# Moving a hidden head projection, six output products and nine score calls a few rows earlier in a hand-written order

## The chip, the cores and the metric

One core of a Trainium2 chip runs the whole kernel. The time is device microseconds of one execution, from start to end; the number given is the median of three runs. Five engines work side by side, each through its own instructions in order: PE (TensorE, matrix products), DVE (VectorE), ACT (ScalarE), POOL (GpSimd) and SP (SyncE, which here only starts transfers). They meet through semaphores.

## The reference

Two blocks, one after the other, on 512 tokens of width 1024 in f32. The first block is a pair of convolution mixers and a PEER layer: each token picks 16 of 16384 experts in each of 8 heads, and an expert is one row of `u` (a dot product with the token) and one of `v` (added with a weight).

```python
hn = rms_norm(h, norm_mix_g[l]); proj = hn @ w_in[l]
xv, bg, cg, ga, gg = jnp.split(proj, splits, axis=-1)
y_sc = short_conv_mixer(xv, bg, cg, sc_conv_w[l])          # 3 taps
y_cf = conformer_conv_mixer(ga, gg, cf_conv_w[l], ...)     # 31 taps, layer norm, silu
h = h + jnp.concatenate([rms_norm(y_sc, ...), rms_norm(y_cf, ...)], -1) @ w_out[l]
hn = rms_norm(h, norm_ffn_g[l])
# PEER: q = hn @ w_q; scores against sub_keys; top 16 of 16 x 16 sums per head
u_sel = jnp.take(u, idx, axis=0)
act = jax.nn.gelu(jnp.einsum("chkd,cd->chk", u_sel, xc))
v_sel = jnp.take(v, idx, axis=0)
h = h + jnp.einsum("chk,chkd->cd", act * gates, v_sel)
```

The second block is a feed-forward layer, two kinds of attention, and a second feed-forward layer.

## The kernel before

The 512 tokens are four tiles of 128. Tile 0 goes through the mixers first and alone, then the expert loop starts on it. The loop has 512 steps, called rows here: tile 0 is rows 0 to 127, tile 1 rows 128 to 255, and so on; a head's 16 experts are 16 rows. In each row POOL gathers one expert pair (`u` and `v`, 128 x 2048 f32, 1 MB) into one of seven buffers (`pair_54` to `pair_60`), DVE takes the dot product (`dot`, L2009), ACT makes the weight and spreads it on a small diagonal (`weigh`, `diag`, L2101), and for rows under 256 PE adds two rows' `v` at a time (`add_pair`, at odd rows: `add_pair(18)` stands at row 19). POOL may gather row i only when row i - 7 has been used (`row_used`), so it runs seven rows ahead and no more.

All else of the first block is hung between these rows by hand. On each engine a few "strands" are walked by the row number: a strand yields the row at which its next piece is due (`Paced.until(i)`), and the piece is put behind the work of row i. A row number is therefore not a time. It fixes what stands in front of what on one engine; a piece that has to wait holds up all that stands behind it there.

- PE strands: `pieces` are the input products of tiles 1 to 3 (`PIECE_ROWS`, inputs `xt_rest`); `heads` are the query products of tile 0, heads 2 to 7 (`Q_ROW`, L139; `head_q`, inputs `ht`, then `head_S` four rows later); `later` has the last output products (`y_out("ycf", ...)`, inputs `yt_rest`), the mean squares and the turning of normed rows (`turned_rows("hn", ...)`, inputs `hn`); `calls` are query products and scores of tiles 1 to 3 (`CALL_ROW`).
- ACT: at `VAR + 9`, row 83, `gained` scales `yt_rest` (semaphore `y_gained`, which each `y_out` awaits); `row_squared` and `row_turned` (which fills `ht`) stand at rows 95 to 114. DVE has `y_mean`, `y_added`, `mean_of`, `row_out` at rows 92 to 107, POOL the rates at 97 to 110. DVE also copies lists that PE has permuted: `lists_back(2, 0)` at row 23, `lists_back(6, 0)` at row 87; PE's `permute` for them stand at rows 20 and 84.
- Weights come through a ring of three buffers (`raw_49`, `raw_50`, `raw_51`). SP starts chunk i when the last user of chunk i - 3 is done (`through`, `ENDS`). The order is wq2, sc0, sc1, sc2, wq3, sc3, bg0, ...; so wq3, the weights of head 3, goes into the buffer of sc0. The last user of sc0 is input piece 9, whose second half is PE's at row 19 (`PIECE_ROWS` has (17, 19) for it).

Later, from row 264 on, the second block of tiles 0 and 1 is paced in the same way, and after the loop tiles 2 and 3 go through it.

Of the kernel before, what the change touches and what calls it, by code (L numbers as in the profile page):

```python
# [7 lines left out]
P = 128  # L8
# [96 lines left out]
def clock(row):  # L105
# [4 lines left out]
    for n, us in PACE:  # L110
        if left <= n:
# [24 lines left out]
PIECES = [(name, c, j) for name, n in (("cf", 4), ("sc", 4), ("bg", 2)) for c in range(n) for j in range(2)]  # L136
PIECE_ROWS = [(1, 3), (3, 5), (7, 9), (11, 13), (15, 17), (17, 19), (21, 21), (25, 27), (27, 29), (31, 31), (33, 35), (35, 37),
              (41, 43), (43, 45), (47, 47), (49, 51)]
Q_ROW = {2: 5, 3: 23, 4: 37, 5: 53, 6: 62, 7: 76}  # L139
SC_SQUARES, SC_OUT = 59, [61, 63, 65, 67, 71, 73]  # L140
MEAN, VAR = 70, 74
CALLS = [(0, 1, 2), (1, 1, NT), (2, 1, NT), (0, 2, NT)] + [(h, 1, NT) for h in range(3, 8)]
CALL_ROW = [106, 116, 126, 136, 146, 156, 166, 176, 186]
CALL_OF = {(h, t): c for c, (h, a, b) in enumerate(CALLS) for t in range(a, b)}


# [179 lines left out]
def program(nc, x, meta, wts, uv, rows, cols, pos, ident, tri, mask, out):  # L326
    with ExitStack() as ctx:
# [333 lines left out]
        def products(e):  # L661
# [209 lines left out]
            def later():  # L871

                yield MEAN
                e.wait_ge(taps_done, 8)
                colsum("mean", 1, [YTR[:, 4 + ct, :] for ct in range(4)], REST)
                yield VAR
                e.wait_ge(sq_wide, 10)
                colsum("var", 1, wide_var, REST)
                for t in range(1, NT):
                    for h in range(2):  # L880
                        yield 82 + 4 * t + 2 * h
                        e.wait_ge(y_hi, 16)
                        y_out("ycf", 2 * t + h, ring_weights(("wout", 1 + 2 * h), 4), lambda k: YTR[:, k, (t - 1) * P:t * P], 4)
                    e.wait_ge(sq_wide, 10 + t)
                    mean_squares("mc", t, [wide_ms[t - 1]])
                for t, due in ((1, 100), (2, 104), (3, 110)):
                    yield due
                    turned_rows("hn", "hn", t, HN[t])
                for j in range(2):
                    yield 112 + 2 * j  # L890
                    doubled(1, j)

            def calls():
# [4 lines left out]
            def call(c):  # L898

                h, a, b_ = CALLS[c]  # L900
                n = (b_ - a) * P
                yield CALL_ROW[c]
                for t in range(a, b_):
                    taken(e, "hn", 2 * t)
                    taken(e, "hn", 2 * t + 1)
                w = ring_weights(("wr", h), 8)
                for s in range(2):
                    o, done = fresh("q3", 2 * c + s)
                    for kt in range(8):
                        if kt % 4 == 0:  # L910
                            yield CALL_ROW[c] + (4 * s + kt // 2 if n > P else 0)
                        ins = mm(o[:, 0:n].rearrange("p (t n) -> p t n", n=P), w[:, kt, s * P:(s + 1) * P], HT[:, a:b_, kt, :],
                                 kt == 0, kt == 7)
                    ins.then_inc(done, 1)
                yield CALL_ROW[c] + (8 if n > P else 2)
                for s in range(2):
                    taken(e, "q3", 2 * c + s)
                    o, done = fresh("S3", 2 * c + s)
                    for t in range(b_ - a):
                        ins = mm(o[:, t * P:(t + 1) * P], QT[c % 2][:, s, t * P:(t + 1) * P], kv_[:, 2 * h + s, :], True, True)  # L920
                    ins.then_inc(done, 1)
# [329 lines left out]
        def vector(e):  # L1251
# [654 lines left out]
            def later():  # L1906

                yield MEAN + 3
                centred(1, YTR[:, 4:8, :], REST)
                yield VAR + 3  # L1910
                variance(1, rstdr, REST)
                yield VAR + 6
                spread(1, YTR[:, 4:8, :], rstdr, REST)
                for stage, t, due in (("m", 1, 92), ("y", 1, 94), ("m", 2, 96), ("s", 1, 97), ("y", 2, 98), ("r", 1, 99),
                                      ("m", 3, 100), ("s", 2, 101), ("y", 3, 102), ("r", 2, 103), ("s", 3, 105), ("r", 3, 107)):
                    yield due
                    if stage == "m":
                        y_mean("mc", t, 4 + t, 5 + t)
                    elif stage == "y":
                        y_added(t)  # L1920
                    elif stage == "s":
                        mean_of("hn", t)
                    else:
                        row_out(t)
# [163 lines left out]
            c = NORMS["1B"] + 1  # L2088
# [8 lines left out]
        def scalar(e):  # L2097
# [92 lines left out]
            def gained(dst, gname, ct):  # L2190
                act(dst, dst, ACT.Copy, scale=col(gname, ct)).then_inc(y_hi, 1)
# [357 lines left out]
            def row_squared(t):  # L2549
                for h in range(2):  # L2550
                    taken(e, "ycf", 2 * t + h)
                squared("hn", t, resid[:, t, :], HN[t])
# [14 lines left out]
            def call(c):  # L2567

                h, a, b_ = CALLS[c]
                n = (b_ - a) * P  # L2570
                for s in range(2):
                    yield CALL_ROW[c] + (4 + 4 * s if n > P else 1)
                    o, out_ = filled(e, "q3", 2 * c + s)
                    act(QT[c % 2][:, s, 0:n], o[:, 0:n], ACT.Copy).then_inc(out_, 1)
                for s in range(2):
                    yield CALL_ROW[c] + (9 + s if n > P else 3)
                    o, out_ = filled(e, "S3", 2 * c + s)
                    act(S[:, a:b_, 2 * h + s, :], o[:, 0:n].rearrange("p (t n) -> p t n", t=b_ - a), ACT.Copy).then_inc(out_, 1)

# [8 lines left out]
            def rest():  # L2588

                for ct, due in ((1, 0), (2, 9), (3, 17)):  # L2590
                    yield due
                    rest_gate(ct)
                    yield due + 3
                    rest_tap(ct)
                for ct, due in enumerate((21, 26, 33, 39)):
                    yield due
                    rest_xv(ct)
                    yield (25, 33, 37, 43)[ct]
                    rest_sc_tap(ct)
                yield 57  # L2600
                for ct in range(4):
                    taken(e, "R", 16 + ct)
                for t in range(3):
                    yield 57 + t // 2
                    act(wide_ms[t].rearrange("p (c n) -> p c n", c=4), cubed(YTR[:, 0:4, :], t), ACT.Square).then_inc(sq_wide, 1)
                e.wait_ge(sq_wide, 6)
                for ct in range(4):
                    yield 59 + ct // 2
                    gained(YTR[:, ct, :], "g_sc", ct)
                yield MEAN + 4  # L2610
                taken(e, "mean", 1)
                filled(e, "ms", 1)
                for ct in range(4):
                    act(wide_var[ct], YTR[:, 4 + ct, :], ACT.Square).then_inc(sq_wide, 1)
                yield VAR + 4
                taken(e, "var", 1)
                act(rstdr, rstdr, ACT.Sqrt).then_inc(rt_wide, 1)
                yield VAR + 7
                e.wait_ge(nrm, 2)
                filled(e, "var", 1)  # L2620
                for ct in range(4):
                    act(YTR[:, 4 + ct, :], YTR[:, 4 + ct, :], ACT.Silu, scale=col("ln_g", ct), bias=col("ln_b", ct)).then_inc(silu_cf, 1)
                yield VAR + 8
                e.wait_ge(silu_cf, 8)
                for t in range(3):
                    act(wide_ms[t].rearrange("p (c n) -> p c n", c=4), cubed(YTR[:, 4:8, :], t), ACT.Square).then_inc(sq_wide, 1)
                yield VAR + 9
                e.wait_ge(sq_wide, 13)
                for ct in range(4):
                    gained(YTR[:, 4 + ct, :], "g_cf", ct)  # L2630
                yield 95
                row_squared(1)
                yield 99
                row_squared(2)
                yield 103
                row_turned(1)
                row_squared(3)
                yield 108
                row_turned(2)
                yield 114  # L2640
                row_turned(3)
                yield 115
                doubled(1)

            def calls():
# [84 lines left out]
        def pool(e):  # L2730
# [64 lines left out]
            def rest():  # L2795

                yield 70
                y_rate("ms", 1, 1, 4)
                for stage, t, due in (("m", 1, 97), ("m", 2, 101), ("s", 1, 102), ("m", 3, 105), ("s", 2, 106), ("s", 3, 110)):
                    yield due  # L2800
                    if stage == "m":
                        y_rate("mc", t, 4 + t, 5 + t)
                    else:
                        rate("hn", t)
# [162 lines left out]
```

## Time and profile before

| | |
|---|---|
| median of 3 runs | 2395.28 us (2392.64 to 2398.1) |
| the profiled execution | 2395.28 us, of which its span is 2393.5 us |
| PE busy | 2046.8 us (86%) |
| DVE busy | 1767.5 us (74%) |
| ACT busy | 1174.0 us (49%) |
| POOL busy | 732.3 us (31%) |
| bytes moved | 777.72 MB, 325 GB/s on average |

What lies between the span and the time is 1.8 us. Busy shares are means over stages with different limits: the stages that matter here are rows 19 to 31 (about 180 to 220 us from the start of the span) and rows 80 to 112 (about 370 to 470 us). An arrow behind a row of the trace names who ended the engine's idle time before it.

### The profile page before, as it was taken

Reading aid. Unit: us, or ns where it says so; the run is one execution under the profiler, and the core shown is the slowest. Engines: PE = TensorE matmul, PEld = TensorE weight load, DVE = VectorE, ACT = ScalarE, POOL = GpSimd, SP = SyncE. Lnnn points to the kernel's source line nnn. Section 1 sums busy time; section 2 is a strip of 40 time slices with the busy share of each in tenths; the row PEclk is TensorE's granted clock in tenths of the full one; section 3 lists DMA queues with packets and bytes.
Section 4 is the critical chain, followed back from the end, with each engine's and each line's share of the span. In section 5 each row is a group of like instructions: output and inputs, shape, how many; then the busy total and the mean of one; then the engine's idle time right before and its main releaser. Section 6 shows DMA issues by size and latency. Waiting matters only on the chain. (4 is left out here: it accounts for less than half of the span.)

```text
span 2393.5 us, 29684 instructions
## 1 busy us (share of the span) xinstructions
PE 2046.8 (86%) x9896; PEld 1418.7 (59%) x9896; DVE 1767.5 (74%) x3454; ACT 1174.0 (49%) x3850; POOL 732.3 (31%) x637
## 2 busy tenths in 40 slices
PE   8899897887975567999675688799989999999999
PEld 7444443333431126874343565588549978898997
DVE  6489976766778878888899978766675646756564
ACT  4355556665665563433455654433344435444443
POOL 0134433453444453233365643433310001100000
PEclk9999988898997688999885798899999999999999
DMA  9199999999999998999999999999976544224553
GB/s 361 38 399 421 417 362 364 398 395 408 414 420 390 388 401 340 397 421 420 362 406 358 380 417 418 400 417 421 420 299 204 184 165 145 89 89 159 194 177 140
DMA packets 109767, 777.72 MB, mean 325 GB/s; under 512 B 12320, under 2 KB 13088, under 8 KB 16688
## 3 DMA queue, kind: packets, MB, share of 16 engines
q0 software_dynamic: 73728, 536.90, 55.4%
q1 hardware_dynamic: 35888, 238.93, 26.2%
q8 instruction: 79, 1.29, 0.2%
q14 instruction: 72, 0.59, 0.1%
HBM read 773.69 MB, written 2.10 MB: 324 GB/s over the span
## 5 line engine op out<-in xcount | busy, mean ns | idle before, releaser
L2101 ACT ACTIVATE smalls<-smalls 128x1 f32<-128x1 f32 (+1 forms) x2058 | 541.3, 287 | 718.2 <-DVE smalls L2009 700.3
L2829 POOL DMA_INDIRECT pair<-in_uv,idx x512 | 613.2, 1198 | 913.3 <-DVE resid L1265 496.4
L663 PE MATMUL bank<-pair,diag 128*64 128x512 f32 (+1 forms) x1056 | 317.8, 718 | 135.9 <-ACT diag L2101 135.7
L2009 DVE CUSTOM_DVE_ANT_0 pair<-pair,hd 128x1024 f32<-128x1024 f32 x256 | 311.5, 1220 | 139.5 <-DMA pair<-in_uv,idx 138.5
L663 PE MATMUL bank<-ft,raw 128*128 128x256 f32 x1664 | 370.6, 385 | 17.6 <-DVE ft L1259 17.6
L663 PEld LDWEIGHTS bank<-ft,raw 128*128 128x128 f32 x1664 | 321.3, 194 | 62.9 <-issue 18.2
L2009 DVE CUSTOM_DVE_ANT_0 pair<-pair,hn 128x1024 f32<-128x1024 f32 x256 | 312.1, 1219 | 61.8 <-DMA pair<-in_uv,idx 61.1
L1265 DVE SCALAR_TENSOR_TENSOR resid<-pair,smalls,resid 128x1024 f32<-128x1024 f32 x243 | 310.9, 1279 | 0.7 <-ACT smalls L2101 0.6
L1259 DVE TENSOR_TENSOR half<-raw,half 128x1024 fp32r<-128x1024 f32 (+2 forms) x184 | 212.0, 1191 | 122.6 <-ACT half L2101 121.1
L663 PEld LDWEIGHTS bank<-pair,diag 128*64 128x64 f32 (+1 forms) x1056 | 78.3, 157 | 312.2 <-ACT diag L2101 182.6
L2101 ACT ACTIVATE half<-raw 128x1024 fp32r<-128x1024 f32 (+2 forms) x184 | 179.5, 1023 | 90.9 <-PE bank L663 90.7
L663 PE MATMUL bank<-ft_hi,half 128*128 128x256 f32 x960 | 176.9, 285 | 1.6 <-DVE ft_early L1259 1.5
L663 PE MATMUL bank<-raw,hidden 128*128 128x512 f32 x352 | 151.4, 592 | 0.0
L663 PEld LDWEIGHTS bank<-ft_hi,half 128*128 128x128 f32 x960 | 149.9, 190 | 2.2 <-issue 1.8
L2101 ACT ACTIVATE smalls<-smalls,gat 128x1 f32<-128x1 f32 x512 | 143.4, 280 | 0.0
L663 PE MATMUL bank<-ft_late_hi,half 128*128 128x256 f32 x704 | 127.6, 284 | 2.3 <-DVE ft_late_lo L1259 2.3
L2734 POOL TENSOR_TENSOR smalls<-smalls,mh 128x1 f32<-128x1 f32 (+1 forms) x21 | 16.6, 796 | 358.3 <-DVE smalls L1262 358.1
L663 PE MATMUL bank<-ht,raw 128*128 128x128 f32 (+2 forms) x480 | 116.3, 393 | 4.7 <-ACT scores L2101 3.4
L663 PEld LDWEIGHTS bank<-raw,hidden 128*128 128x128 f32 x352 | 66.9, 190 | 83.3 <-issue 83.0
L663 PE MATMUL bank<-half,hidden_hi 128*128 128x512 f32 x352 | 110.8, 395 | 1.6 <-DVE half L1259 1.6
L663 PEld LDWEIGHTS bank<-ft_late_hi,half 128*128 128x128 f32 x704 | 109.6, 190 | 2.6 <-issue 2.5
L663 PEld LDWEIGHTS bank<-ht,raw 128*128 128x128 f32 x480 | 73.0, 193 | 55.0 <-issue 32.0
(328 smaller groups left out, 3194.4 us busy)
## 6 DMA issues: line engine op xcount, KB each, us to landing
raw<-in_wts SPq DMA_DIRECT2D x199, 1024.0 KB, 8.9
pair<-in_wts SPq DMA_DIRECT2D x11, 1024.0 KB, 16.1
pair<-in_uv,idx POOLq DMA_INDIRECT x512, 10.7
raw<-in_wts SPq DMA_DIRECT2D x10, 512.0 KB, 6.3
raw<-in_wts SPq DMA_DIRECT2D x4, 720.0 KB, 6.2
resid<-in_x SPq DMA_DIRECT2D x4, 512.0 KB, 10.3
out<-resid SPq DMA_DIRECT2D x8, 256.0 KB, 5.8
raw<-in_wts SPq DMA_DIRECT2D x2, 768.0 KB, 6.4
```

The costliest lines, as they stand in the source:

```text
L663: return e.matmul(o, a, b, start=start, stop=stop)
L1259: return e.tensor_tensor(o, a, b, op)
L1265: return e.scalar_tensor_tensor(out=o, in0=a, scalar=s, in1=b, op0=op0, op1=op1)
L2009: e.tensor_tensor_reduce(b[:, 0:1024], b[:, 0:1024], x_, 1.0, 0.0, ALU.mult, ALU.add, actv[:, i % 8:i % 8 + 1]).then_inc(dotted, 1)
L2101: return e.activation(o, i, f, **kw)
L2734: e.tensor_tensor(nrs[0:n, c:c + 1], nqs[0:n, c:c + 1], mh[0:n, 0:1], ALU.pow).then_inc(n_rs, 1)
L2829: e.indirect_dma_start(pair[i % NPAIR], None, uv, bass.IndirectOffsetOnAxis(ap=idx[:, n % SLOTS, k:k + 1], axis=0)).then_inc(pairs_in[i % ...
```

## The change

Only row numbers change. Head 3's query product on PE goes from row 23 to row 19 (its copy on ACT from 27 to 23, its scores from 27 to 23 on PE and from 30 to 26 on ACT). The six output products of `ycf` go from rows 86 to 96 to rows 82 to 92, and what follows them on PE, DVE, ACT and POOL goes four rows earlier with them. The first score call goes from row 106 to 98, the others four rows earlier (116 to 112, and so on); within a call the copies out of the banks on ACT are one row (queries) or two rows (scores) later behind the call's first row than before.

```diff
-Q_ROW = {2: 5, 3: 23, 4: 37, 5: 53, 6: 62, 7: 76}
+Q_ROW = {2: 5, 3: 19, 4: 37, 5: 53, 6: 62, 7: 76}
-CALL_ROW = [106, 116, 126, 136, 146, 156, 166, 176, 186]
+CALL_ROW = [98, 112, 122, 132, 142, 152, 162, 172, 182]
@@ PE, later()
-                        yield 82 + 4 * t + 2 * h
+                        yield 78 + 4 * t + 2 * h
-                for t, due in ((1, 100), (2, 104), (3, 110)):
+                for t, due in ((1, 96), (2, 100), (3, 106)):
-                    yield 112 + 2 * j
+                    yield 108 + 2 * j
@@ PE, call()
-                yield CALL_ROW[c] + (8 if n > P else 2)
+                yield CALL_ROW[c] + (8 if n > P else 4)
@@ DVE, later()
-                for stage, t, due in (("m", 1, 92), ("y", 1, 94), ("m", 2, 96), ("s", 1, 97), ("y", 2, 98), ("r", 1, 99),
-                                      ("m", 3, 100), ("s", 2, 101), ("y", 3, 102), ("r", 2, 103), ("s", 3, 105), ("r", 3, 107)):
+                for stage, t, due in (("m", 1, 88), ("y", 1, 90), ("m", 2, 92), ("s", 1, 93), ("y", 2, 94), ("r", 1, 95),
+                                      ("m", 3, 96), ("s", 2, 97), ("y", 3, 98), ("r", 2, 99), ("s", 3, 101), ("r", 3, 103)):
@@ ACT, call()
-                    yield CALL_ROW[c] + (4 + 4 * s if n > P else 1)
+                    yield CALL_ROW[c] + (5 + 4 * s if n > P else 3)
-                    yield CALL_ROW[c] + (9 + s if n > P else 3)
+                    yield CALL_ROW[c] + (11 + s if n > P else 7)
@@ ACT, rest()
+                yield 91
+                row_squared(1)
                 yield 95
-                row_squared(1)
+                row_squared(2)
                 yield 99
-                row_squared(2)
-                yield 103
                 row_turned(1)
                 row_squared(3)
-                yield 108
+                yield 104
                 row_turned(2)
-                yield 114
+                yield 110
                 row_turned(3)
-                yield 115
+                yield 111
                 doubled(1)
@@ POOL, rest()
-                for stage, t, due in (("m", 1, 97), ("m", 2, 101), ("s", 1, 102), ("m", 3, 105), ("s", 2, 106), ("s", 3, 110)):
+                for stage, t, due in (("m", 1, 93), ("m", 2, 97), ("s", 1, 98), ("m", 3, 101), ("s", 2, 102), ("s", 3, 106)):
```

PE around row 19, in the kernel before. `xt_rest` with `raw_50` is the second half of input piece 9 with the chunk sc0; `smalls,idt` is the permute of row 20; the pair rows are `add_pair(20)`, of row 21. The head is not there yet.

```order
L663 MATMUL bank<-xt_rest,raw_50 128x384 [waits weights_landed1]
L663 MATMUL bank<-xt_rest,raw_50 128x384 x3
L663 MATMUL bank<-smalls,idt 64x8 [waits bank1_out,routed]
L663 MATMUL bank<-smalls,idt 64x8 x3
L663 MATMUL bank<-pair_60,diag_109 64x512 [waits diag_made]
L663 MATMUL bank<-pair_54,diag_110 64x512
```

The same place in the changed kernel. `ht` with `raw_50` is the query product of head 3 with the chunk wq3.

```order
L663 MATMUL bank<-xt_rest,raw_50 128x384 [waits weights_landed1]
L663 MATMUL bank<-xt_rest,raw_50 128x384 x3
L663 MATMUL bank<-ht,raw_50 128x128 [waits bank0_out,weights_landed1]
L663 MATMUL bank<-ht,raw_50 128x128 x7
L663 MATMUL bank<-ht,raw_50 128x128 [waits weights_landed1]
L663 MATMUL bank<-ht,raw_50 128x128 x7
L663 MATMUL bank<-smalls,idt 64x8 [waits bank1_out,routed]
L663 MATMUL bank<-smalls,idt 64x8 x3
L663 MATMUL bank<-pair_60,diag_109 64x512 [waits diag_made]
```

The user of `raw_50` that frees it and the user that needs its next content now stand next to each other, ahead of the permute and the pair.

PE around row 82 in the changed kernel, `add_pair(80)`, the first `ycf` product, `add_pair(82)` and the permute of row 84. Before, the pairs 82 and 84 and both permutes stood in front of the first such product.

```order
L663 MATMUL bank<-pair_57,diag_105 64x512
L663 MATMUL bank<-pair_58,diag_106 64x512
L663 MATMUL bank<-raw_51,yt_rest 128x512 [waits bank2_out,weights_landed2,y_gained]
L663 MATMUL bank<-raw_51,yt_rest 128x512 x3
L663 MATMUL bank<-pair_59,diag_107 64x512 [waits diag_made]
L663 MATMUL bank<-pair_60,diag_108 64x512
```

PE around row 98 in the changed kernel: the turned rows of tile 1 (row 96), `add_pair(96)`, the first score call's query product, `add_pair(98)`.

```order
L683 MATMUL bank<-idt,hn_92 128x128 [waits bank7_out]
L683 MATMUL bank<-idt,hn_92 128x128 x3
L663 MATMUL bank<-pair_59,diag_105 64x512 [waits diag_made]
L663 MATMUL bank<-pair_60,diag_106 64x512
L663 MATMUL bank<-pair_59,diag_105 64x512
L663 MATMUL bank<-pair_60,diag_106 64x512
L663 MATMUL bank<-ht,raw_50 128x128 [waits weights_landed1,bank0_out,bank7_out,bank6_out]
L663 MATMUL bank<-ht,raw_50 128x128 x7
L663 MATMUL bank<-ht,raw_50 128x128 [waits bank2_out]
L663 MATMUL bank<-ht,raw_50 128x128 x7
L663 MATMUL bank<-pair_54,diag_107 64x512 [waits diag_made]
```

Before, four pairs and the second tile's turned rows stood between the turned rows of tile 1 and this product, and ACT's `row_turned(1)`, which clears banks 6 and 7 and fills `ht`, stood at row 103 against PE's 106; now it is at row 99 against PE's 98.

## Rows read from the trace of the kernel before

**Rows 1.** The page: DMA share in tenths, in 40 slices of 59.8 us.
```profile
DMA  9199999999999998999999999999976544224553
```

**Rows 2.** Busy time by stretch: length, engines (instructions), PEclk, DMA share, GB/s.
```profile
190.00:310.00 120.00, 108.87 (x463) 53.67 (x462) 109.22 (x231) 66.50 (x258) 48.48 (x43) 0.95 1.01 419
...
390.00:400.00 10.00, 6.90 (x30) 2.84 (x27) 4.22 (x10) 9.34 (x39) 5.26 (x5) 0.52 0.66 247
400.00:430.00 30.00, 30.00 (x99) 12.09 (x98) 17.32 (x45) 14.39 (x57) 12.27 (x12) 1.00 0.91 338
430.00:510.00 80.00, 63.94 (x287) 27.84 (x286) 53.47 (x113) 51.88 (x200) 40.83 (x39) 0.89 1.00 404
```

**Rows 3.** Timeline of PE, rows 19 to 24: start, length, instruction, idle before.
```profile
183.91 2.85 PE L663 MATMUL bank<-xt_rest,raw 128*128 128x384 f32 x8
186.69 0.41 PE L663 MATMUL bank<-smalls,idt 128*64 128x8 f32 x8
187.82 1.94 PE L663 MATMUL bank<-pair,diag 128*64 128x512 f32 x8 [0.73 <-ACT diag L2101]
...
197.15 3.84 PE L663 MATMUL bank<-ht,raw 128*128 128x128 f32 x32
```

**Rows 4.** The weight chunk wq3: its issue by SP, and issue to landing.
```profile
L614 SPq DMA_DIRECT2D raw<-in_wts x1: 328/328/328, 186.8 to 186.8; - x1
...
DMA to landing us min/median/max: 9.1/9.1/9.1
```

**Rows 5.** Timeline of POOL: the gathers of rows 26 and 27.
```profile
187.45 1.38 POOL L2829 DMA_INDIRECT pair<-in_uv,idx  x1 [0.30 <-issue]
190.04 1.19 POOL L2829 DMA_INDIRECT pair<-in_uv,idx  x1 [1.22 <-PE bank L663]
```

**Rows 6.** Timeline of DVE: the list copy of row 23, dots 24 and 26.
```profile
190.33 0.17 DVE L1999 CAST idx<-bank 128x16 uint32<-128x16 f32 x1
...
192.91 1.23 DVE L2009 CUSTOM_DVE_ANT_0 pair<-pair,hd 128x1024 f32<-128x1024 f32 x1 [1.23 <-DMA pair<-in_uv,idx]
...
199.14 1.23 DVE L2009 CUSTOM_DVE_ANT_0 pair<-pair,hd 128x1024 f32<-128x1024 f32 x1
```

**Rows 7.** Timeline of PE: the pairs 80, 82 and 84.
```profile
379.33 3.51 PE L663 MATMUL bank<-pair,diag 128*64 128x512 f32 x8 [6.39 <-ACT diag L2101]
387.73 3.68 PE L663 MATMUL bank<-pair,diag 128*64 128x512 f32 x8 [4.88 <-ACT diag L2101]
...
394.84 3.68 PE L663 MATMUL bank<-pair,diag 128*64 128x512 f32 x8 [3.10 <-ACT diag L2101]
```

**Rows 8.** Timeline of ACT: `gained` of row 83, and `row_turned(1)` of row 103.
```profile
389.65 2.12 ACT L2101 ACTIVATE yt_rest<-yt_rest,colt 128x384 f32<-128x384 f32 x4
...
448.50 1.06 ACT L2101 ACTIVATE ht<-bank 128x512 f32<-128x512 f32 x2
```

**Rows 9.** Timeline of POOL: gathers of rows 89, 103 and 105.
```profile
391.94 1.05 POOL L2829 DMA_INDIRECT pair<-in_uv,idx  x1 [0.18 <-issue]
...
434.88 1.11 POOL L2829 DMA_INDIRECT pair<-in_uv,idx  x1 [3.08 <-PE bank L663]
...
440.22 1.05 POOL L2829 DMA_INDIRECT pair<-in_uv,idx  x1 [0.17 <-issue]
```

**Rows 10.** Timeline of DVE: dots 89, 99 and 105.
```profile
397.52 1.23 DVE L2009 CUSTOM_DVE_ANT_0 pair<-pair,hd 128x1024 f32<-128x1024 f32 x1 [3.43 <-DMA pair<-in_uv,idx]
...
433.34 1.22 DVE L2009 CUSTOM_DVE_ANT_0 pair<-pair,hd 128x1024 f32<-128x1024 f32 x1
...
450.67 1.23 DVE L2009 CUSTOM_DVE_ANT_0 pair<-pair,hd 128x1024 f32<-128x1024 f32 x1 [1.25 <-DMA pair<-in_uv,idx]
```

**Rows 11.** Timeline of PE: the last output product, pair 96, the first call's product.
```profile
428.24 3.70 PE L663 MATMUL bank<-raw,yt_rest 128*128 128x512 f32 x8
...
432.65 1.94 PE L663 MATMUL bank<-pair,diag 128*64 128x512 f32 x8
...
456.03 3.84 PE L663 MATMUL bank<-ht,raw 128*128 128x128 f32 x32
```

## The prediction

> **What bounds the kernel now.** I read the page first, for the slices in which the transfers are full: from about 120 to 1730 us the DMA row shows 9 in nearly every tenth [rows 1]. The expert loop lives there, so in that stretch the bytes set the pace, and a microsecond in which the DMA engines have nothing to do is lost for good unless a later gap is shortened. The busy times by stretch give the sizes [rows 2]: from 190 to 310 us the DMA share is 1.01 and the rate 419 GB/s, with PE at 108.87 and DVE at 109.22 of 120 us. Nothing has room there; a delay put in at row 19 can't be made up before 310 us. From 390 to 400 us the share is 0.66, from 400 to 430 us it is 0.91 with PE busy for all of 30.00 us, so here PE (six output products beside the pairs) holds the gathers back, and 3.4 + 2.7 = 6.1 us of transfer time is idle. From 430 to 510 us the share is 1.00 again. Then I read the timelines of PE, POOL, DVE and ACT around the three places at which something moves past a wait. The chain from a late pair to the end is always the same: PE's `add_pair(i)` frees two buffers, POOL gathers rows i + 7 and i + 8, DVE's dot of these rows, ACT's diagonal, PE's next pair.
>
> **Place 1, head 3 at row 19.** The move puts the query product behind the very product that frees its buffer. That one ends at 183.91 + 2.85 = 186.8 us [rows 3]. SP starts wq3 at 186.8, and it lands 9.1 us later, at 195.9 [rows 4]. Before, PE had the pair 20, two input products, a permute and the pair 22 to do in this time, and began the head at 197.15 [rows 3], so the wait was covered to the microsecond. Now all this stands behind it, and PE idles for 9.1 us. What the product takes then is not in the trace: at the full clock it is 3.84 us [rows 3], and at the lower of the two levels, 1.2 instead of 2.4 GHz, it would be 7.7; after 6.39 us of idling a pair took 3.51 us against 1.94 [rows 7, 3]. I take the middle, 5.8, a product that begins at the lower level and ends at the full one: the head ends at 201.7, and the permute of row 20 (0.41, rows 3) at about 202.2. The rest follows on two ways.
> DVE awaits this permute at row 23; its copy stood at 190.33 [rows 6], so it is 11.9 us late. It gives back its own wait for the gather of row 24, 1.23 us [rows 6]: 10.7 late.
> PE's pair 20 ends at 202.2 + 1.94 = 204.1 instead of 189.8, so the gather of row 27 goes out at 204.3 instead of 190.04 [rows 5]. The last one in flight is row 26's, issued at 187.45 [rows 5] and taken by DVE at 199.14 [rows 6]. The DMA engines run dry then. PE gets 3.84 us back at row 23, where the head no longer stands, which leaves 14.3 - 3.8 = 10.5 us.
> Both say about 10.5; I take 10, as DVE then has three landed rows to work off without waits. Below, 7: the product at the full clock (-2) and a chunk that lands a microsecond sooner beside fewer gathers. Above, 13: the product all at the lower level (+1.9) and a slow restart.
> The Trainium skill says in "DMA: Bandwidth & Descriptors", section "Queues, rings and completion order", that each DMA engine takes turns between the queues it has work for. By it the chunk would move at half the rate beside the gathers, and 1 MB at 419 GB/s for 2.5 us would be 5 us, with the fixed part of about 2 us that the page states an estimate of 7, and the sum would be 2 us less. The row shows 9.1 with gathers beside it, and the wait here begins in the same state, so I stay with the row.
>
> **Place 2, the output products at row 82.** The first waits for `y_gained`, which ACT gives at row 83, at 389.65 + 2.12 = 391.8 [rows 8]. Before, PE did the pair 82 at 387.73 in the meantime [rows 7]; now the pair is queued behind the product. With the product (3.70, rows 11; about 1.9 more after the idle time) and the pair (1.94), the gather of row 89 goes out at 399.5 instead of 391.94 [rows 9], 7.5 us late, and dot 89, which waited for its data already (3.43 us, rows 10), moves with it. But in this stretch PE is the bound, and its work is only put in another order. Before, it began the six products behind the pair 84, at 394.84 + 3.68 and a permute, 398.8 [rows 7], and had them and six pairs done with the pair 96, at 434.6 [rows 11]: 35.8 us. Now the same mix (six products, pairs 82 to 92) starts at 391.8, so it ends at 391.8 + 1.9 + 35.8 = 429.5, and the pairs 94 and 96 follow with nothing between them, by 433.4. The gather of row 103 then goes out at 433.6 instead of 434.88 [rows 9]. Net 0: below, -2, above, +6 if the late dots keep PE from running through.
>
> **Place 3, the first score call at row 98.** Its product needs ACT's `row_turned(1)`, at row 99, where it stood three rows behind it before. ACT reaches it after dot 99, the weight and a gate (about 0.7), and takes 1.06 us [rows 8]; then the product takes 3.84 [rows 11] or up to 7.7 after PE has idled. Only then comes the pair 98, which before ran as soon as its diagonal was there. It is 5.6 to 9.5 us later, and with it the gathers of rows 105 and 106. Cover: the gather of row 105 took from 440.22 to 450.67 to be used [rows 9, 10], that of row 89, with the DMA engines dry, from 391.94 to 397.52, 5.6 us; so 4.9 us were queueing, and hide that much. Left are 0.7 to 4.6 us, and since dot 99 (433.34 before, rows 10) hangs on a gather that now goes out behind the last product, up to 3 more. I take 4: below, 0, above, 8.
>
> **The rest.** Stages of tiles 1 to 3 and the other calls keep their distances, four rows earlier. The first score product of a call now awaits a copy one row further on, some 2.5 us, at eight calls, under the same 4.9 us of queueing and a DMA share of 1.00 [rows 2]. Later query weights are still loaded from the same releases. 0, from -2 to +3. No bytes and no instructions are added or removed. What is late at 470 us stays late: rows 128 on are paced by bytes and rows, and the part behind the loop by PE alone.
>
> **Sum.** The profiled execution took 2395.28 us with a span of 2393.5 and is itself the median, so: 2395.3 + 10 + 0 + 4 = 2409.3. All lower ends give 2398, all upper ones 2425.
>
> **Rivals.** A, the wait at row 19 is made up later. The 6.1 us of idle transfer time between 390 and 430 us could shrink when DVE arrives with less in hand; +10 - 6 and hardly anything at place 3 is 2400. Against it: rows are tied together, so a gap caused by PE's order moves along with the delay.
> B, the places add up. Place 2 keeps most of its 7.5 us and place 3 comes to 6: 10 + 6 + 6, 2417. For it: the DMA share was already 0.66 there. Against it: PE's count of work above.
> C, faster. The output products fill PE's idle time around row 82 and the 6.1 us of idle transfers are won: 2389. It needs place 1 to cost nothing, that is, wq3 must be under way 9.1 us before PE is at its head, by 177.7, and the row says 186.8. It speaks against itself, except if SP's release is not the one I read from the ring.
> D, the new order hides itself everywhere (the queues on all three places are deeper than read): 2395.
>
> **How the numbers follow.** Forecast 0.64, A 0.16, B 0.12, C 0.04, D 0.04. The predicted time is the forecast's, 2409.3. The range is 2400 to 2419: it takes in the forecast's own bounds save for the corners, the upper half of A and most of B. Under 0.2% (4.8 us) no measurement of this kernel can tell from no change; A lies just at that line, and I count a quarter of it and all of D as the same: 0.08; faster 0.04; slower 0.88.
>
> **What would show it.** Place 1 is right if the head's first matmul waits about 9 us for a weight transfer near 187 us, the lists of row 23 are copied near 202 and the dots from row 32 on come about 10 us later, and the DMA share in 200 to 210 falls well under 1. Place 2: the gather of row 89 later by over 7 us more than the shift, that of row 103 by no more than the shift. Place 3: a wait of PE on ACT's `ht` near row 98, and dot 105 four more late. It is wrong if the distance of the dots at row 64 is under 5 us, or if it shrinks between rows 128 and 256.

## The result, and the profile after

The changed kernel takes 2454.74 us (median of 4 runs, 2449.09 to 2457.12), the kernel before 2393.96 us beside it (4 runs, 2391.11 to 2398.1). The ratio is 1.0249, with a 95% interval of 1.0224 to 1.0274: slower by 59.6 us, about four times the 14 us that were forecast, and far outside the range. The profiled execution took 2449.59 us, 5 less than its median, with a span of 2447.7 us, so two profiles side by side show only 54 of the difference.

No byte and no instruction was added, and the page shows it: 777.72 MB and the same engines with the same groups. What it shows of the loss is the DMA row over time, which answers to [rows 1] (slices of 61.2 us here):

```profile
DMA  8198998899889998999999999999986544224554
GB/s 353 56 398 333 410 391 327 363 363 373 333 345 391 395 398 342 403 404 421 382 394 365 376 413 421 419 402 419 420 351 206 179 173 160 72 99 158 175 187 138
```

The page is too coarse to say which place costs what. For that I set the dots of the two profiles beside each other: the start of DVE's dot of row n, changed minus before. Where the number rises, time is being lost at that place. It is worked out from the timelines of DVE, in us:

```
row of the dot      16    32    48    64    80    96   112   128   144   160   176   192   256   384   504
before           166.8 214.4 264.6 314.9 369.0 421.2 468.1 511.2 553.9 604.2 646.6 693.1 865.1  1330  1751
changed, later by  0.4  12.9  13.7  13.3   9.5  18.4  21.0  21.2  32.3  36.5  46.2  54.7  55.0  53.4  51.8
```

One profile of each kernel is compared here. At row 16, ahead of every change, the kernels of this document differ by up to 1.5 us, so a step of that size says nothing. There are four steps: +13 at row 19 (of which 4 come back by row 80), +9 between rows 80 and 96, +3 up to row 112, and +34 between rows 112 and 192, where the calls of the other heads stand. After row 192 nothing more is lost, and 3 us come back by row 504. Between the sampled rows 96 and 112 the lateness dips to 14.5 us at row 103 and is 20.0 at row 105, so where the second step ends and the third begins is a matter of the row; together they are 11.5 us. The prediction had the first at +10, the second at 0, the third at +4, and the last, by far the largest, at 0.

**The head at row 19**, in the timelines of PE, DVE and POOL (start, length, engine, line, operation, idle time before it), to be read against [rows 3, 5, 6]:

```profile
196.18 6.25 PE L663 MATMUL bank<-ht,raw 128*128 128x128 f32 x32 [8.98 <-DMA raw<-in_wts]
202.36 0.41 PE L663 MATMUL bank<-smalls,idt 128*64 128x8 f32 x8
202.61 1.92 PE L663 MATMUL bank<-pair,diag 128*64 128x512 f32 x8
202.81 0.17 DVE L1999 CAST idx<-bank 128x16 uint32<-128x16 f32 x1 [11.94 <-PE bank L663]
204.81 1.30 POOL L2829 DMA_INDIRECT pair<-in_uv,idx  x1 [15.54 <-PE bank L663]
```

The product waits 8.98 us for its chunk, and everything of this row waits behind it: the permute, the list, the pair, and so the next gather. Busy time by stretch answers to [rows 2]; the columns are the same:

```profile
190.00:200.00 10.00, 3.82 (x18) 3.82 (x19) 0.87 (x2) 1.61 (x7) 0.00 (x0) 0.55 0.75 310
200.00:210.00 10.00, 10.00 (x54) 6.10 (x55) 5.27 (x10) 3.56 (x14) 2.25 (x2) 0.94 0.32 102
220.00:320.00 100.00, 87.92 (x364) 42.56 (x365) 90.89 (x196) 53.65 (x210) 41.74 (x36) 0.95 1.01 414
532.00:748.00 216.00, 162.81 (x620) 74.25 (x618) 137.46 (x358) 108.94 (x434) 81.10 (x77) 0.87 0.88 349
```

At 200 to 210 us the transfers stand at 0.32 and 102 GB/s; from 220 us on they are full again, so nothing is made up. The last line is rows 128 to 192, the stretch of the calls. It is 216 us long at a DMA share of 0.88. The same rows took 182 us before, with a share of 1.00:

```profile
511.00:693.00 182.00, 150.75 (x599) 68.04 (x598) 136.38 (x357) 107.27 (x433) 80.31 (x73) 0.94 1.00 410
```

0.12 of 216 us is 26 us of idle transfer time: here too the gathers were held back.

**The output products**, on PE, from the first of them to pair 96, with DVE and POOL around it; it answers to [rows 7, 9 to 11]:

```profile
401.33 6.04 PE L663 MATMUL bank<-raw,yt_rest 128*128 128x512 f32 x8 [8.81 <-ACT yt_rest L2101]
407.30 1.94 PE L663 MATMUL bank<-pair,diag 128*64 128x512 f32 x8
...
433.10 3.70 PE L663 MATMUL bank<-raw,yt_rest 128*128 128x512 f32 x8
436.63 0.95 PE L663 MATMUL bank<-onest,wide_ms 128*128 128x1 f32 x8
437.51 3.65 PE L663 MATMUL bank<-pair,diag 128*64 128x512 f32 x16
441.10 1.09 PE L683 MATMUL bank<-idt,hn 128*128 128x128 f32 x8
446.83 3.54 PE L663 MATMUL bank<-pair,diag 128*64 128x512 f32 x8 [4.64 <-ACT diag L2101]
...
439.56 1.23 DVE L2009 CUSTOM_DVE_ANT_0 pair<-pair,hd 128x1024 f32<-128x1024 f32 x1 [2.23 <-DMA pair<-in_uv,idx]
...
447.58 1.46 POOL L2734 TENSOR_TENSOR smalls<-smalls,mh 128x1 f32<-128x1 f32 x1 [2.87 <-DVE smalls L1262]
449.23 0.99 POOL L2829 DMA_INDIRECT pair<-in_uv,idx  x1 [0.19 <-issue]
450.65 0.94 POOL L2829 DMA_INDIRECT pair<-in_uv,idx  x1 [0.43 <-PE bank L663]
```

PE runs through from 401.3 to about 442 without idling, and then has nothing to do: pair 96 waits 4.64 us for its diagonal. Dot 96 had waited for its data, whose gather hangs on the pair 88. That pair stands behind four products now and stood behind two before; it ends at 427.7 us instead of 411.0, which is 7 us more than the shift of 9.5. Meanwhile POOL waits 2.87 us at a rate that now stands at row 98, with the gather of row 102 queued behind it. The gather of row 103 goes out at 450.65 us.

**The calls.** One boundary of two of them, at 572 to 600 us, on PE, on ACT and on POOL:

```profile
573.08 0.71 PE L663 MATMUL bank<-keys,qt 128*128 128x128 f32 x4
576.48 1.02 PE L663 MATMUL bank<-keys,qt 128*128 128x128 f32 x4 [2.69 <-ACT qt L2101]
577.43 3.27 PE L663 MATMUL bank<-pair,diag 128*64 128x512 f32 x8
589.52 4.94 PE L663 MATMUL bank<-ht,raw 128*128 128x384 f32 x8 [8.83 <-ACT scores L2101]
594.39 1.94 PE L663 MATMUL bank<-pair,diag 128*64 128x512 f32 x8
...
584.05 0.36 ACT L2101 ACTIVATE scores<-bank 128x256 f32<-128x256 f32 x1
589.01 0.36 ACT L2101 ACTIVATE scores<-bank 128x256 f32<-128x256 f32 x1
...
582.22 1.07 POOL L2829 DMA_INDIRECT pair<-in_uv,idx  x1 [0.30 <-issue]
596.61 0.94 POOL L2829 DMA_INDIRECT pair<-in_uv,idx  x1 [13.32 <-PE bank L663]
```

PE has the score product of the old call done by 577.5 us. It is at the first query product of the next call by 580.7 and idles for 8.83 us until ACT has copied the second score bank at 589.01 us. The copy takes 0.36 us; what is waited for is its place in ACT's queue, behind the weights of two more rows. POOL issues nothing for 13.32 us. The waits of PE from 480 to 760 us sum this up (waited for: us in total, times, longest), first the changed kernel and then the kernel before:

```profile
PE bank L663 <- ACT scores L2101: 46.5, 7, 9.0
PE bank L663 <- ACT qt L2101: 11.9, 8, 2.7
PE bank L663 <- ACT diag L2101: 10.5, 5, 3.9
PE bank L663 <- DVE idx L1999: 3.0, 1, 3.0
```

```profile
PE bank L663 <- ACT diag L2101: 45.4, 22, 5.5
PE bank L663 <- DVE idx L1999: 9.0, 4, 3.1
PE bank L663 <- ACT scores L2101: 3.4, 4, 1.1
PE bank L663 <- ACT qt L2101: 2.7, 2, 2.2
```

Seven waits are seven boundaries of calls (first rows 122 to 182). The reason is in the table of banks: the query products of a call use `p.add("q3", [0, 2])`, its score products `p.add("S3", [3, 0])`. Bank 0 holds the second scores, and the next call, ten rows later, begins in bank 0. PE is there at row + 10. ACT's copy stood at row + 10 as well, and now stands at row + 12.

### The profile page after: what moved, and what is told of

The parts are those of the page before. It is cut to its first block and busy times, and to the rows that moved or that the text cites. A ratio compares the mean times of both kernels' runs of the same rounds, so it can differ in the third digit from the quotient of the medians.

```text
span 2447.7 us, 29685 instructions
## 1 busy us (share of the span) xinstructions
PE 2056.8 (84%) x9896; PEld 1425.8 (58%) x9896; DVE 1768.1 (72%) x3454; ACT 1175.5 (48%) x3850; POOL 731.7 (30%) x637
## 2 busy tenths in 40 slices
DMA packets 109767, 777.72 MB, mean 318 GB/s; under 512 B 12320, under 2 KB 13088, under 8 KB 16688
## 3 DMA queue, kind: packets, MB, share of 16 engines
q1 hardware_dynamic: 35888, 238.93, 25.4%
## 5 line engine op out<-in xcount | busy, mean ns | idle before, releaser
L663 PE MATMUL bank<-pair,diag 128*64 128x512 f32 (+1 forms) x1056 | 311.1, 704 | 109.5 <-ACT diag L2101 109.1
L663 PE MATMUL bank<-ht,raw 128*128 128x128 f32 (+2 forms) x480 | 132.2, 433 | 62.6 <-ACT scores L2101 46.5
L663 PEld LDWEIGHTS bank<-ht,raw 128*128 128x128 f32 x480 | 82.6, 217 | 116.2 <-issue 78.6
```

What stands on the lines that cost most here:

```text
L663: return e.matmul(o, a, b, start=start, stop=stop)
```

## The experiments

The theory after this reading: score copies behind the next call's start cost the 34 us between rows 112 and 192, the head about 13, the output products 9. The rival: the calls are paid for by their shift of four rows (other loads, other neighbours) or by the query copies, and the late score copies only show a wait that hides another. Each kernel ran beside the kernel before on the same chip, in three rounds (the last in five). The lateness tables are worked out as above.

**The late score copies, taken away and put in alone.** The changed kernel with these copies back at + 9 and + 10:

```diff
-                    yield CALL_ROW[c] + (11 + s if n > P else 7)
+                    yield CALL_ROW[c] + (9 + s if n > P else 7)
```

> The changed kernel with one thing put back: ACT copies a call's scores out of their banks 9 and 10 rows behind the call's first row, as before, not 11 and 12. Theory S (shared bank): the second score copy frees bank 0, and the next call's first product, ten rows behind the call, needs bank 0; with the copy at row +12 PE has to stand still from row +10 until ACT is past row +12, about 4.9 us at each of seven calls (dots 120 to 192: 20.5 to 54.7 us late, 34 in all). Expected then: about 34 us faster than the changed kernel, 2415 to 2423 us, and the lateness of the dots stays at 19 to 22 us from row 112 on. Rival P (phase): what costs is that the calls stand four rows earlier against DVE's routes and the weight loads; then it stays at 2445 to 2455.

Measured 2423.0 us, ratio 1.0112 (1.0095 to 1.0129), the upper end of what was expected. The dots were expected at 19 to 22 us late from row 112 on and are 26.9 to 34.1 late: rows 112 to 192 still lose 5.6 us with the copies on time, and the cause of these stayed open. The kernel before with these copies late:

```diff
-                    yield CALL_ROW[c] + (9 + s if n > P else 3)
+                    yield CALL_ROW[c] + (11 + s if n > P else 3)
```

> The kernel before with one thing added: the score copies of the eight wide calls at rows +11 and +12 instead of +9 and +10. Theory S: seven calls at ten rows' distance lose about 4.9 us each, 2424 to 2432 us, with waits of PE's query products on ACT's score copies near 5 to 9 us. Rival P: within 3 us of the kernel before, since the calls stand where they stood.

Measured 2428.73 us, ratio 1.0136 (1.0119 to 1.0153).

```
later by, at row    80    96   112   128   144   160   176   192   256
after_copy9       14.3  23.1  26.9  27.9  32.5  29.6  33.8  32.5  34.1
before_copy11      1.3   0.4   1.1   1.5   7.5  11.0  23.8  28.7  36.7
```

One number of one stage is worth 32 us when taken away and 34 us when put in, by the medians. (By the dots of row 192 it is 22 and 29. The profile of the changed kernel is 5 us under its median, and the execution of after_copy9 that was profiled took 2429.4 us, 6 above its median, so the medians count here. In before_copy11 the last of the seven boundaries is at row 186, and what it costs shows behind row 192 only.) PE's waits in the same stretch went along, and before_copy11 reads like the changed kernel:

```profile
PE bank L663 <- ACT scores L2101: 54.5, 7, 10.7
PE bank L663 <- ACT diag L2101: 12.8, 9, 5.5
```

**The bank or the lateness.** The changed kernel with its late copies, but with the second score product in bank 2, which the next call needs only for its second query product:

```diff
-        p.add("S3", [3, 0])
+        p.add("S3", [3, 2])
```

> The changed kernel with its late score copies kept, but the second score product of a call written to bank 2, not bank 0. Bank 2 is next needed by the next call's second product, at row +14, behind the copy at row +12. Theory S: the waits at the seven calls go, though the copies are as late as ever, and the time is 34 us shorter: 2415 to 2423. Rival L (lateness itself: scores or ACT's work at these rows delay routes or weights): no change, 2445 to 2455.

Measured 2422.83 us, ratio 1.0119 (1.0102 to 1.0136). No wait on scores is left in the stretch. The late copies cost nothing by themselves (2422.83 us against 2423.0 with the copies on time); they cost where they hold a bank that the start of the next stage needs. The Trainium skill says in "Perfetto Trace Analysis", section "Matmuls", that groups of matmuls that don't depend on each other should rotate through different banks, so that the copy out of one overlaps the matmuls of the next. The trace agrees, with 46.5 us of waits where two calls meet in bank 0 and none where they don't. The same edit in the kernel before:

> The kernel before with the second score product of each call in bank 2, not bank 0. Of its own four waits of PE on ACT's score copies between 480 and 760 us, 3.4 us in all, none should be left. Theory Q (these waits lie under queued gathers): within 2 us of before. Rival: up to 3.4 us faster, 2391 to 2393.

Measured 2395.87 us, ratio 1.0004 (0.9992 to 1.0016). Its 3.4 us of waits on scores cost nothing, so removing them wins nothing.

**How much wait is free.** The kernel before with the score copies one row late, `(10 + s if n > P else 3)`:

> The kernel before with the score copies at rows +10 and +11: PE's next call, at +10, has to await ACT's row +11, one row on instead of two. Theory S: a part of the 34 us of before_copy11; the diagonal of row +11 is awaited by PE's next pair in any case, so the added wait is the copy and the product behind it, 1 to 2.5 us a call: 2402 to 2412. Rival: any inversion costs the same, 2424 to 2432.

Measured 2405.72 us, ratio 1.0043 (1.0029 to 1.0057), with this wait:

```profile
PE bank L663 <- ACT scores L2101: 29.1, 7, 6.1
```

And with only the query copies one row late, `(5 + 4 * s if n > P else 1)`, which is the other half of the changed kernel's call:

> The kernel before with ACT's query copies of the wide calls one row later (rows +5 and +9 instead of +4 and +8). PE's second score product stands at row +8, so it now awaits a copy of ACT's row +9. Theory Q1 (this is the 6 to 8 us that rows 112 to 192 still lose with the score copies put back): 2400 to 2405. Rival (the wait lies under queued gathers): within 2 us of before, and the 6 to 8 us come from the calls' place.

Measured 2397.11 us, ratio 1.0012 (1.0003 to 1.0021), with this wait:

```profile
PE bank L663 <- ACT qt L2101: 16.9, 7, 3.9
```

The 3.0 us of the query copies lie above the rival's 2 and below the 6 to 8 of theory Q1. Per wait, with seven waits each: 2.4 us cost 3.0 / 7 = 0.4, 4.2 us cost 10.1 / 7 = 1.4, and 7.8 us cost 33.9 / 7 = 4.8. Of every wait some 2 to 3 us are not paid for, and what goes beyond is.

PE's other waits say where the unpaid part goes. Summed over the same rows in each trace, from dot 112 to dot 204, all of PE's idle time is 51.0 us in the kernel before, 53.4 in before_qt5, 57.4 in before_copy10 and 81.0 in before_copy11. The added idle time, 2.4, 6.4 and 30.0 us, makes up most of what each kernel loses, 3.0, 10.1 and 33.9; a start or end some rows away changes it by up to 3 us. The new waits partly take the place of old ones: those on diagonals fall from 34.3 us to 25.4, 15.9 and 17.7. The changed kernel, with 81.5 us, reads like before_copy11. The query copies are thereby ruled out as the cause of the 34 us.

**The head alone.** The kernel before with `Q_ROW = {..., 3: 19, ...}`:

> The kernel before with head 3 at row 19 alone. Theory W (the weight chunk starts only when its neighbour's last product is done): PE waits 9 us, the dots are 12.9 us late by row 32 and 9.5 by row 80, as in the changed kernel, and the time is 9 to 13 us longer: 2403 to 2408. Rival: most of it is made up in the idle transfer time behind 390 us, and the time is 0 to 5 us longer.

Measured 2409.85 us, ratio 1.0055 (1.0035 to 1.0075): 13 us by the ratio, 15 by the medians, and slightly more than the upper end of what was expected. The dots are 10.8 us late at row 80 and 10.0 at row 160; another 6.4 come between there and row 504, and their cause stayed open. On PE:

```profile
197.20 6.61 PE L663 MATMUL bank<-ht,raw 128*128 128x128 f32 x32 [8.95 <-DMA raw<-in_wts]
```

And at row 21, `Q_ROW = {..., 3: 21, ...}`, where a permute, the pair 20 and two input products stand between the release and the head:

> The kernel before with head 3 at row 21, behind two input products, not at 19. The chunk lands near 195.9 us, and PE is at row 21's end near 195. Theory W (only the part of the transfer that nothing covers costs): within 3 us of before. Rival (moving the head out of its gap costs in itself, by what it holds up): more than 5 us longer.

Measured 2397.47 us, ratio 1.0013 (0.9997 to 1.0029). On PE:

```profile
189.99 5.43 PE L663 MATMUL bank<-xt_rest,raw 128*128 128x384 f32 x16
196.02 3.84 PE L663 MATMUL bank<-ht,raw 128*128 128x128 f32 x32 [0.61 <-DMA raw<-in_wts]
```

Two rows later this work covers the transfer: the wait is 0.61 us instead of 8.95, and the loss is 3 us, at the edge of what can be told from none. What costs is the position directly behind the release.

**The tail and the calls alone.** The changed kernel with the head back at row 23 and the score copies on time:

```diff
-Q_ROW = {2: 5, 3: 19, 4: 37, 5: 53, 6: 62, 7: 76}
+Q_ROW = {2: 5, 3: 23, 4: 37, 5: 53, 6: 62, 7: 76}
-                    yield CALL_ROW[c] + (11 + s if n > P else 7)
+                    yield CALL_ROW[c] + (9 + s if n > P else 7)
```

> The changed kernel with head 3 back at row 23 and the score copies back at +9 and +10: what is left are the output products at row 82, the first call at row 98 and the calls four rows earlier. after_copy9, which has the head at 19 too, took 2423, and the head alone cost 15. Theory A (the costs add): 2406 to 2411. Theory B (the head's delay is partly worked off in the gaps that places 2 and 3 open, so the sum is less than its parts): 2411 to 2416.

Measured 2412.22 us, ratio 1.006 (1.0038 to 1.0082), 1 us into the range of theory B; the interval takes in theory A's range as well. The same with the first call at row 102, behind ACT's `row_turned(1)`, and that call's offsets as before (in the changed kernel they had grown by two rows for the query copies and PE's score products and by four for the score copies):

```diff
-CALL_ROW = [98, 112, 122, 132, 142, 152, 162, 172, 182]
+CALL_ROW = [102, 112, 122, 132, 142, 152, 162, 172, 182]
-                yield CALL_ROW[c] + (8 if n > P else 4)
+                yield CALL_ROW[c] + (8 if n > P else 2)
-                    yield CALL_ROW[c] + (5 + 4 * s if n > P else 3)
+                    yield CALL_ROW[c] + (5 + 4 * s if n > P else 1)
-                    yield CALL_ROW[c] + (9 + s if n > P else 7)
+                    yield CALL_ROW[c] + (9 + s if n > P else 3)
```

> As tail_calls, but the first score call at row 102 (its copies at rows 103 and 105, its scores on PE at 104), behind ACT's row_turned(1) of row 99. Theory T (place 3 costs because PE reaches the call before ACT has filled ht): 3 to 7 us faster than tail_calls, dot 112 as much less late. Rival: the call's work, not its wait, costs; then it is within 2 us of tail_calls.

Measured 2409.99 us, ratio 1.0052 (1.0037 to 1.0067). And that one with the output products at rows 84 to 94, one row behind ACT's `gained` of row 83:

```diff
-                        yield 78 + 4 * t + 2 * h
+                        yield 80 + 4 * t + 2 * h
```

> As tail_call102, but the six output products at rows 84 to 94, behind ACT's row 83, not at 82. Between rows 80 and 96 tail_call102 loses 8.4 us. Theory Y (PE at row 82 stands before ACT's row 83, and the pair 82 behind it): nearly all of it goes, 2400 to 2405 us. Rival (any earlier place of these products costs, as they hold up pairs): 2407 to 2411.

Measured 2398.7 us, ratio 1.0023 (1.001 to 1.0036): less than the 2400 to 2405 that were expected, and 7 us by the ratios, 10 by the medians, less than tail_call102 loses.

```
later by, at row    64    80    96   112   128   144   160   176   192   504
tail_calls         0.8  -3.5   5.1   9.1  10.9  16.8  13.5  18.0  16.8  16.4
tail_call102       1.9  -0.1   8.3   7.2   7.4  14.1  10.9  15.1  13.7  14.5
tail84             0.0   0.8   0.7   0.7   1.2   8.1   1.9   5.9   4.6   2.4
```

Between rows 80 and 96 the two with the products at 82 lose 8.6 and 8.4 us, as the changed kernel did (8.9), and the one with them at 84 loses nothing (-0.1). The wait behind it is the same in both (PE, 360 to 420 us), and absent in the third:

```profile
PE bank L663 <- ACT yt_rest L2101: 8.8, 1, 8.8
```

Between rows 96 and 112 the call at row 98 loses 4.0 us and the one at row 102 none (-1.1), while PE's waits on `ht` fall from 8.6 to 1.1 us; at row 192 and in the medians 3 and 2 us of this are left, inside the intervals. Expected were 3 to 7 us, and the rival's limit was 2. So place 3 is located by its wait, but that it costs a few us is likely and no more.

**All orders mended.** The changed kernel with every producer's row ahead of its consumer's, and everything else left early: head at 21, products at 84, first call at 102, query copies as before, score copies late but in bank 2:

```diff
-Q_ROW = {2: 5, 3: 19, 4: 37, 5: 53, 6: 62, 7: 76}
+Q_ROW = {2: 5, 3: 21, 4: 37, 5: 53, 6: 62, 7: 76}
-CALL_ROW = [98, 112, 122, 132, 142, 152, 162, 172, 182]
+CALL_ROW = [102, 112, 122, 132, 142, 152, 162, 172, 182]
-        p.add("S3", [3, 0])
+        p.add("S3", [3, 2])
-                        yield 78 + 4 * t + 2 * h
+                        yield 80 + 4 * t + 2 * h
-                yield CALL_ROW[c] + (8 if n > P else 4)
+                yield CALL_ROW[c] + (8 if n > P else 2)
-                    yield CALL_ROW[c] + (5 + 4 * s if n > P else 3)
+                    yield CALL_ROW[c] + (4 + 4 * s if n > P else 1)
-                    yield CALL_ROW[c] + (11 + s if n > P else 7)
+                    yield CALL_ROW[c] + (11 + s if n > P else 3)
```

> The changed kernel's earlier rows with each inversion mended: head 3 at row 21, output products at 84 to 94, first call at 102, query copies back at +4 and +8, score copies still late at +11 and +12 but with the second score product in bank 2. Theory (the 59 us are these inversions and nothing else): 2393 to 2400. Rival (earlier rows cost or win in themselves): over 2402, or under 2391.

Measured 2401.22 us, ratio 1.003 (1.0015 to 1.0044), 1 us above what the theory expected and 1 us below where the rival began, so the orders named here are most of the loss and not shown to be all of it. 52 of the changed kernel's 60 us are gone, 7 are left. By the dots, 3.3 us stand there at row 32 (3.0 in before_head21), 4.4 come between rows 64 and 80, 4.7 between 128 and 192, and 2.4 go again by row 504. In rows 64 to 80 this kernel's order differs from that of tail84, which loses 0.8 there, by nothing but the head 45 rows earlier; in rows 128 to 192 the calls are four rows earlier, and tail84 loses 3.4 and tail_call102 6.3 there, too. The causes of these two stayed open; profiles of kernels that are alike up to row 80 (tail_calls and tail_call102) differ by 3.4 us there. None of the kernels tried beats the kernel before.

**Do the parts add up?** Head alone 0.55% (before_head19). Output products and calls, with score copies on time, 0.60% (tail_calls). Both together were measured in after_copy9, 1.12% against a sum of 1.15%. The late score copies are the rest by subtraction, 2.49 - 1.12 = 1.37%, and alone in the kernel before they cost 1.36% (before_copy11), which makes 2.51% of three separate measurements against 2.49%. Each of the three has an interval of about 0.2% either way, some 4 to 5 us; that they meet to 1 us is in part luck.

## Why the prediction was wrong

Two of the four terms failed: the output products, put at 0, and the rest, put at 0, where the late score copies had no price at all. The other two had the mechanism.

**Place 1, +10: the mechanism right, the size low.** Forecast a wait of about 9 us, measured 8.98; lists of row 23 near 202, copied at 202.81; the gather of row 27 at 204.3, seen at 204.81; dots from row 32 later by about 10, seen 12.9 to 13.7. Alone it costs 13 to 15 us, at or above the upper end of 7 to 13. One term sized low is the head product at the lower clock: 6.25 and 6.61 us where 5.8 was taken. The rest of the difference was not assigned to a term. By the rule of the Trainium skill in "DMA: Bandwidth & Descriptors", section "Queues, rings and completion order", the chunk would have taken turns with the gathers; the estimate that I worked out from it, at half the rate, was 7 us. In two traces PE waits 8.98 and 8.95 us, and the row of before was the better guide.

**Place 2, 0 (-2 to +6): failed**, by 9 us at the dot of row 96, by 7 to 10 in the runs (tail_call102 against tail84). Its start was right (forecast 391.8 and the 9.5 us of shift, 401.3, seen 401.33), and so was the run of six products and six pairs (429.5 + 9.5 = 439.0, seen about 439.4). The step that failed is "the pairs 94 and 96 follow with nothing between them". I counted PE's work and took it that PE would never run out of it. But each pair held up behind a product holds a gather back, and eight rows later the dot comes late: PE ran out at about 442 us and waited 4.64 us for the diagonal. The gather of row 103 went out at 450.65 us, 15.8 later and not 8.2. The mechanism was in the prediction's own upper end ("if the late dots keep PE from running through"), and rival B, with 6 us each for places 2 and 3, had it right in kind and nearly in size: its 12 us stand against 11.5 by the dots. Where buffers come free one pair at a time, the sum of an engine's work does not tell when it will run dry; the place of each pair in the order does.

**Place 3, +4: about right**: +2.6 by the dots, the wait on `ht` is there (6.92 us before the product that starts at 457.29 us), and a few us are lost in the pair of runs above.

**The rest, 0 (-2 to +3): failed**, and carries most of the error: 34 us by the dots, 32 to 34 by the runs. The prediction priced the copy of the queries, one row later, and on that one it was at the upper end of its range (0, up to +3, against 3 us in before_qt5). The account of the change listed the score copies as two rows later, and the prediction gave them no price and no reason for that. What was overlooked is the second consumer of a copy out of a bank: whoever needs the bank next. "The other calls keep their distances" holds for the rows of PE among themselves, not for PE's row + 10 against ACT's, which went from row + 10 to row + 12. Its cover of 4.9 us of queueing was also too generous: 2 to 3 us of a wait were not paid for, and PE's idle times show an exchange of waits in their place.

**The tests I had set did not catch it.** "Wrong if the distance of the dots at row 64 is under 5 us, or if it shrinks between rows 128 and 256": at row 64 it was 13.3, and from 128 to 256 it did not shrink but rose by 34. I had guarded only against a loss that is smaller.

**The rivals.** A: of 13.3 us 3.8 came back, between rows 64 and 80 (3.2 in before_head19), but before the place where it looked for them; later gaps grew. B, at 2417, had places 2 and 3 and lacks the calls, as the forecast does. C and D fell: wq3 is released at 186.8 us as read, and none of the queues was deep enough.

## What to carry to other kernels

When a stage is moved on one engine, list for every output bank and every ring buffer not only who reads it but who writes it next, and compare the rows of the two on both engines; here the reuse of a PSUM bank one stage later was worth 32 us, and naming another bank gave it back. A consumer placed directly behind the instruction that frees its own input buffer pays the whole transfer; two rows of other work covered it here. Price a new wait by its length less the waits whose place it takes (2 to 3 us a wait here), and multiply by how often the stage recurs before calling it small.

## What the runs showed of the hardware

A longer wait is not paid in proportion: waits of 2.4 us each are nearly free here and waits of 7.8 us cost 4.8 each. The loss goes with PE's idle time as a whole, which grew by 2.4 and by 30.0 us over the same rows, for losses of 3.0 and 33.9.

What follows an idle time is late, and slow as well. The head product takes 3.84 us after 0.61 us of idling (before_head21) and 6.25 to 6.61 after 9 us; an output product takes 6.04 instead of 3.70 after 8.81. The granted clock in 190 to 200 us of the changed kernel is 0.55, close to the lower of the two levels (1.2 of 2.4 GHz), and 0.94 in the next ten.

The 1 MB chunk took 9 us in every order: 9.1 from issue to landing before [rows 4], 8.9 in before_head19 and before_head21, and PE waited 8.98 in the changed kernel. I had allowed for a landing one microsecond sooner beside fewer gathers. That case did not arise: the gathers already under way kept the transfers full until the chunk had landed, and only then did they run dry. The changed kernel, with the same columns as above:

```profile
194.00:196.00 2.00, 0.00 (x0) 0.00 (x0) 0.00 (x0) 0.00 (x0) 0.00 (x0) 0.50 1.01 418
...
200.00:202.00 2.00, 2.00 (x14) 2.00 (x14) 0.00 (x0) 0.00 (x0) 0.00 (x0) 0.68 0.00 0
```
